# Two units of an input projection as three fp32r products, with the low parts made by GpSimd

**Profile.** One profiled execution on the slowest core, in us unless ns is written; L12 is line 12 of the kernel. 1 busy time (PEld: TensorE's weight loads), 2 busy tenths in 40 slices (PEclk: granted clock), 3 DMA queues, 4 the chain that ended last, 5 costly groups with the idle time before them and its releaser, 6 DMA issues.

```text
span 1767.5 us, 25325 instructions
## 1 busy us (share of the span) xinstructions
PE 1697.7 (96%) x10200; PEld 991.9 (56%) x10200; DVE 963.9 (55%) x1193; ACT 393.3 (22%) x513; POOL 0.8 (0%) x5
## 2 busy tenths in 40 slices
PE   4999999999999999999999999999899999999996
PEld 3888557877777777786444444443344443444442
DVE  5464958867778688556343434343435343434344
ACT  3001024433333333435212112121101010101001
POOL 0000000000000000000000000000000000000000
PEclk9999999999999999999999999999999999999999
DMA  9999548979879788744999999999999999999996
GB/s 369 387 381 338 180 154 314 351 287 352 339 276 360 290 333 341 292 187 156 414 429 428 429 428 428 428 428 429 427 428 428 428 430 428 428 428 430 429 428 291
DMA packets 109973, 642.02 MB, mean 363 GB/s; under 512 B 6115, under 2 KB 6243, under 8 KB 74211
## 3 DMA queue, kind: packets, MB, share of 16 engines
q1 hardware_dynamic: 109490, 639.17, 89.3%
q0 software_dynamic: 144, 1.70, 0.2%
q10 hardware_dynamic: 290, 0.46, 0.1%
HBM read 639.21 MB, written 2.10 MB: 363 GB/s over the span
## 4 chain that ended last, share of the span: by engine, by line
PE 69%; DMA 26%; DVE 2%; issue 1%; DVEq 1%; ACT 0%; SPq 0%; ACTq 0%
DMA ring<-in_exp_w 24%; PE ps L996 15%; PE ps L626 8%; PE ps L721 6%; PE ps L723 6%; PE ps L722 6%; PE ps L939 6%; PE ps L683 5%; PE ps L639 3%; PE ps L917 2%; PE ps L794 2%; PE ps L796 2%; PE ps L795 2%; PE ps L966 1%; DMA r_b<-in_ada_w 1%
## 5 line engine op out<-in xcount | busy, mean ns | idle before, releaser
L996 PE MATMUL ps<-ring 128*64 128x512 f32 x1968 | 447.5, 596 | 14.5 <-DMA ring<-in_exp_w 14.2
L996 PEld LDWEIGHTS ps<-ring 128*64 128x64 f32 x1968 | 136.7, 137 | 281.0 <-issue 262.7
L1835 DVE SCALAR_TENSOR_TENSOR r_h<-ps,stat,r_h 128x1024 f32<-128x1024 f32 x124 | 153.6, 1279 | 132.3 <-PE ps L966 132.3
L1794 DVE TENSOR_TENSOR r_c<-ps,scale 128x512 f32<-128x512 f32 x64 | 44.3, 691 | 309.9 <-PE ps L917 300.7
L722 PE MATMUL ps<-g_lo,h_hi 128*128 128x512 f32 x512 | 199.4, 389 | 0.0
L721 PE MATMUL ps<-mix_hi,h_hi 128*128 128x512 f32 x384 | 156.6, 408 | 0.0
L1204 ACT ACTIVATE mix_hi<-ring 128x1024 fp32r<-128x1024 f32 x96 | 101.5, 1061 | 222.3 <-PE ps L723 222.3
L723 PE MATMUL ps<-mix_hi,h_lo 128*128 128x512 f32 x384 | 149.6, 390 | 0.0
L626 PE MATMUL ps<-r_h,ring 128*128 128x256 f32 x640 | 141.8, 385 | 1.3 <-ACT r_h L1150 1.3
L1354 ACT ACTIVATE y_hi<-ring 128x512 fp32r<-128x512 f32 x62 | 38.1, 630 | 468.9 <-DVE ring L1822 468.9
L1545 DVE SCALAR_TENSOR_TENSOR r_m<-ring,col,r_m 128x2048 f32<-128x2048 f32 x53 | 124.3, 2346 | 32.3 <-DMA ring<-in_ada_w 32.3
(11 more groups left out here) (281 smaller groups left out, 1726.8 us busy)
## 6 DMA issues: line engine op xcount, KB each, us to landing
ring<-in_exp_w SPq DMA_DIRECT2D x159, 2048.0 KB, 22.6
ring<-in_w_in SPq DMA_DIRECT2D x36, 2048.0 KB, 10.1
ring<-in_ada_w SPq DMA_DIRECT2D x70, 1024.0 KB, 8.3
r_b<-in_exp_w SPq DMA_DIRECT2D x32, 2048.0 KB, 24.1
ring<-in_w_in SPq DMA_DIRECT2D x20, 1024.0 KB, 14.3
r_b<-in_ada_w SPq DMA_DIRECT2D x16, 1024.0 KB, 10.8
ring<-in_w_o SPq DMA_DIRECT2D x8, 2048.0 KB, 9.5
ring<-in_branch_w SPq DMA_DIRECT2D x6, 2048.0 KB, 8.7
```

Source lines behind the costliest of these rows:

```text
L996: last = mm(ps[m * NWIN:(m + 1) * NWIN, 2, :], xe[:, k, :], w[:, o:o + F], start=(k == 0), stop=(k == KT - 1))
L1835: V.scalar_tensor_tensor(out=x1n, in0=ps[:, (6, 4)[t]:(6, 4)[t] + 2, :].rearrange("p b n -> p (b n)"), scalar=tok_w[:, t:t + 1], in1=x1n, ...
```

**Starting point.**

| what | value |
|---|---|
| time, median of 3 runs (lowest to highest) | 1767.01 us (1766.88 to 1769.71) |
| the profiled execution: its own time, its span | 1769.37 us, 1767.5 us |
| mean granted TensorE clock | 0.992 of full speed |
| TensorE busy, weight loads busy | 1697.7 us (96%), 991.9 us |
| VectorE busy, ScalarE busy, GpSimd busy | 963.9 us, 393.3 us, 0.8 us |
| HBM read, mean rate over the span | 639.21 MB, 363 GB/s |

**Computes.**

```python
mod = c @ ada_w[l] + ada_b[l]
sh1, sc1, gt1, sh2, sc2, gt2 = jnp.split(mod, 6, axis=-1)
h = modulate(rmsnorm(x, norm1_g[l]), sh1, sc1)
u = h @ w_in[l]                                   # (256, 2048) @ (2048, 11776)
y_a = pool_mixer(u[..., OFF_A:OFF_B], ...)        # unit 6: 512 columns, pooling
y_b = conformer_conv(u[..., OFF_B:OFF_C], ...)    # depthwise convolution over 31 positions
y_c = short_conv(u[..., OFF_C:OFF_D], ...)
y_d = fourier_mixer(u[..., OFF_D:OFF_G], ...)     # unit 5: 512 columns, 2-D DFT
gates = jax.nn.sigmoid(u[..., OFF_G:]).reshape(b, s, N_BRANCH, d)
merged = (gates[:, :, 0] * y_a + gates[:, :, 1] * y_b
          + gates[:, :, 2] * y_c + gates[:, :, 3] * y_d)
x = x + gt1[:, None, :] * (merged @ w_o[l])
...                                               # rmsnorm, router, experts, final rmsnorm
```

**Change tried.** Units 5 and 6 are computed in three fp32r products each, in 16 pieces of 128x1024 weights (two row blocks). ScalarE copies each piece to one of two buffers `u_hi`, GpSimd subtracts to get the low part in place of the weights, TensorE multiplies. ScalarE splits `h` in four parts instead of one, and GpSimd, not VectorE, makes the four low parts of `h`; it may begin when the head is done, since they overwrite `h`. Units 5 and 6 wait for these parts, which the gate units did before.

```diff
+        u_hi = [at(f"u_hi{i}", [P, 1024], F32R, o) for i, o in enumerate((131072, 131072 + 3072 * 4))]
...
@@ gpsimd
+            def h_low(i):
+                pool.wait_ge(h_split, i + 1)
+                nc.gpsimd.tensor_tensor(h_lo[:, 4 * i:4 * i + 4, :], hT[:, 4 * i:4 * i + 4, :],
+                                        h_hi[:, 4 * i:4 * i + 4, :].bitcast(F32), ALU.subtract).then_inc(h_parts, 1)
+
+            def unit_low(x):
+                pool.wait_ge(u_hi_done, x + 1)
+                o = slice(x % 4 * 1024, (x % 4 + 1) * 1024)
+                q = (Q_UNIT + x // 4) % W_SLOTS
+                nc.gpsimd.tensor_tensor(g_lo[:, q, o], slot(q)[:, o], u_hi[x % 2][:, :].bitcast(F32), ALU.subtract
+                                        ).then_inc(u_lo_done, 1)
+
+            pool.wait_ge(head_used, 4 * HEAD)
+            for i in range(4):
+                h_low(i)
+                unit_low(2 * i)
+                unit_low(2 * i + 1)
+            for x in range(8, 16):
+                unit_low(x)
@@ tensor, unit_N
-                    q = Q_UNIT + 2 * (n - HEAD) + half
-                    pe.wait_ge(w_in_sem[q % W_SLOTS], w_count(q))
-                    w = slot(q % W_SLOTS).rearrange("p (k n) -> p k n", k=8)
-                    for kk in range(8):
-                        k = 8 * half + kk
-                        for t in range(TT):
-                            last = mm(ps[:, u_bank(n) + t, :], hT[:, k, t * P:(t + 1) * P], w[:, kk, :],
-                                      start=(k == 0), stop=(k == KT - 1))
-                    last.then_inc(w_used, 1)
+                    for i in range(4):
+                        x = 8 * (n - HEAD) + 4 * half + i
+                        pe.wait_ge(u_lo_done, x + 1)
+                        if n == HEAD and i % 2 == 0:
+                            pe.wait_ge(h_parts, 2 * half + i // 2 + 1)
+                        hi = u_hi[x % 2][:, :]
+                        lo = g_lo[:, (Q_UNIT + x // 4) % W_SLOTS, i * 1024:(i + 1) * 1024]
+                        for kk in range(2):
+                            k = 8 * half + 2 * i + kk
+                            cols = slice(kk * MIX, (kk + 1) * MIX)
+                            for t in range(TT):
+                                bank = ps[:, u_bank(n) + t, :]
+                                h = h_hi[:, k, t * P:(t + 1) * P]
+                                mm(bank, h, hi[:, cols], start=(k == 0), stop=False)
+                                mm(bank, h, lo[:, cols], start=False, stop=False)
+                                last = mm(bank, h_lo[:, k, t * P:(t + 1) * P], hi[:, cols], start=False,
+                                          stop=(k == KT - 1))
+                        last.then_inc(unit_used, 1)
@@ scalar
-            A(h_hi[:, :, :], hT, ACT.Copy).then_inc(h_split, 1)
-            act.wait_ge(w_used, 2)
+            def unit_high(x):
+                q = Q_UNIT + x // 4
+                if x % 4 == 0:
+                    act.wait_ge(w_in_sem[q % W_SLOTS], w_count(q))
+                if x > 1:
+                    act.wait_ge(unit_used, x - 1)
+                A(u_hi[x % 2][:, :], slot(q % W_SLOTS)[:, x % 4 * 1024:(x % 4 + 1) * 1024], ACT.Copy).then_inc(u_hi_done, 1)
+
+            for i in range(4):
+                A(h_hi[:, 4 * i:4 * i + 4, :], hT[:, 4 * i:4 * i + 4, :], ACT.Copy).then_inc(h_split, 1)
+                if i == 0:
+                    unit_high(0)
+                    unit_high(1)
+            for x in range(2, 10):
+                unit_high(x)
+            act.wait_ge(unit_used, 8)
             act.wait_ge(v_ready, 1)
             A(tmp[0], ps[:, 0:2, :], ACT.Copy).then_inc(unit_saved, 1)
+            for x in range(10, 16):
+                unit_high(x)
...
@@ vector
-            v.wait_ge(h_split, 1)
-            for i in range(2):
-                V.tensor_tensor(h_lo[:, 4 * i:4 * i + 4, :], hT[:, 4 * i:4 * i + 4, :],
-                                h_hi[:, 4 * i:4 * i + 4, :].bitcast(F32), ALU.subtract).then_inc(h_parts, 1)
...
-            v.wait_ge(w_used, 4)
-            for i in range(2, 4):
-                V.tensor_tensor(h_lo[:, 4 * i:4 * i + 4, :], hT[:, 4 * i:4 * i + 4, :],
-                                h_hi[:, 4 * i:4 * i + 4, :].bitcast(F32), ALU.subtract).then_inc(h_parts, 1)
```

More of the change, by code:

```diff
@@ L239, in build @@
         w_in_sem = [sem(f"w_in_sem{i}") for i in range(W_SLOTS)]
-        w_used = sem("w_used")
+        u_hi_done = sem("u_hi_done")
+        u_lo_done = sem("u_lo_done")
+        unit_used = sem("unit_used")
         h_split = sem("h_split")
@@ L450, in gate_w @@
                 if x < W_SLOTS and g == 0:
-                    sp.wait_ge(w_used, q - 7)
+                    sp.wait_ge(unit_used, 4 * (q - 7))
                 else:
@@ L715, in gate_unit @@
                         k = 2 * i + kk
-                        if j == 0 and g == 0 and k % 4 == 0:
-                            pe.wait_ge(h_parts, k // 4 + 1)
                         cols = slice(kk * MIX, (kk + 1) * MIX)
@@ L1169, in _ @@
             A(pq[:, :, 0:S], brT[:, 1, :, :], ACT.Square).then_inc(ln_step, 1)
-            act.wait_ge(w_used, 4)
+            act.wait_ge(unit_used, 16)
             A(tmp[1], ps[:, 4:6, :], ACT.Copy).then_inc(unit_saved, 1)
```

**After the run.** The edit cost 2.3% of the run time.

| | before | after |
|---|---|---|
| time, median (lowest to highest) | 1767.2 us (1766.88 to 1769.71), 4 runs | 1809.75 us (1808.73 to 1810.36), 4 runs |
| ratio, 95% interval | | 1.0233 (1.0222 to 1.0245) |
| the profiled execution: its own time, its span | 1769.37 us, 1767.5 us | 1808.73 us, 1806.9 us |
| mean granted TensorE clock | 0.992 | 0.981 |
| TensorE, VectorE, ScalarE, GpSimd busy | 1697.7, 963.9, 393.3, 0.8 us | 1687.6, 976.7, 410.1, 86.6 us |

The change costs 42.5 us. TensorE has 10.1 us less work and the launch is 2.3% longer.

What follows compares the result with a forecast made beforehand. TensorE was taken to bound this stretch. The loop spends nearly all of the 11.4 us matmul gain, about 0; strict turns at SBUF add 31 us, taken as 26 for partial overlap: 1793 us, range 1767 to 1808.

Steps and rivals of the forecast that it cites:

- The matmuls: Units 5 and 6 on TensorE: three fp32r terms at 0.68 us replace 0.858 us a product, removing 11.4 us.
- GpSimd's price: GpSimd's subtraction in units 5 and 6: assumed 2.4 us, twice VectorE's 1.22 us, as no row prices it.
- The loop: Units 5 and 6: copy, subtraction and matmuls take 3.1 us a piece, unit 5 3.6, spending nearly the whole gain.
- the collision: Convolution beside units 5 and 6: VectorE and GpSimd hold each other up at SBUF, costing 26 us.
- strict turns: Convolution and GpSimd's 20 subtractions come one after the other; unit 6 ends near 275 us instead of 244, 31 us more.
- partial overlap gives less: Convolution beside GpSimd: some overlap lowers the 31 us of strict turns to 26 us.
- The same sum, its second half: Units 5 and 6, rest of the strict-turns sum: GpSimd's 48 us of subtractions, then a last piece of 2.7 us.
- The path: End of the convolution gates TensorE's sums, at 228.8 us in the kernel before.

**Why the prediction was wrong.**

The forecast was 1793 us, 26 us slower; the measured loss is 42.5 us, to 1809.75. The direction and the place were right; the size, and the way in which the two engines meet, were not.

- **The matmuls.** 64 products at 0.858 us become 64 triples at 0.68 us, 11.4 us less. TensorE's busy time in the whole profile fell by 10.1 us. It buys nothing, because TensorE waits for the low parts.
- **GpSimd's price.** No row of before had it; twice VectorE's 1.22 us was assumed. The 16 subtractions of weights have a mean of 2.44 us and run at 2.40 where nothing disturbs them. This held. The Trainium skill, GPSIMD Engine Reference, "Performance versus the Vector engine", states 4.5 us for twice the elements, from which 2.25 us was estimated; the measurement is a little above it.
- **The loop.** It was said that copy, subtraction and matmuls with two buffers give 3.1 us a piece against 3.43 before, unit 5 3.6 us a piece after a start of two subtractions, and that this spends the gain, about 0 us. Added up as said (4.8 + 8 x 3.6 + 8 x 3.1 = 58.4 us against 54.9) it is already 3.5 us slower. In the changed kernel two pieces take 6.7 us (GpSimd's starts 256.27 and 262.98), 3.36 us a piece: in a cycle of two pieces the chain shows some 0.25 us between the engines, and 3.0 us of matmuls instead of 2.72, as the first matmul behind a wait takes 0.5 us. With the lockout taken away (the convolution's second input read from PSUM) the change was 5.7 us slower than the kernel before with the same edit, 1772.68 against 1766.98 us, of which 4.8 us is the start of unit 5 behind two subtractions (186.4 to 191.2). "About 0" was off by 5.7 us.
- **The step that failed: the collision.** The prediction let GpSimd and the convolution take strict turns, added up 36.5 us of convolution, 48 us of GpSimd and 2.7 us for the last piece, 87.2 us from the head's end where the kernel before took 56.7, made it 31 us, and then took off 5 us since "partial overlap gives less". There were no turns during the convolution, and nothing overlapped. GpSimd's first subtraction took 38.65 us, until 2.2 us after the last of the convolution's back-to-back operations, and the convolution itself was not stretched (47.58 us against 47.59). All 20 subtractions were done only after it. The turns came later: beside GpSimd, the 12 operations of the short convolution took 18.6 us instead of 4.4.
- **The same sum, its second half.** Up to the start of unit 5 the sum gives 36.5 + 4.8 = 41.3 us, and 41.1 were measured; this came out by the order "one after the other" and not by the turns: in a run where turns were brought about by a forced pause, unit 5 started 4.8 us after the head. That the two add up alike is luck. Behind it the sum packs GpSimd's other 18 subtractions and the last piece tight, 45.9 us, and drops the loop that the prediction had itself set up. Measured were 57.7 us, and this 11.8 us is the larger part of the miss. The first 10 of the 18 took 27.5 us where the sum had 24, and the last 8 with the last piece 30.3 us where it had 21.9: GpSimd waits 0.3 to 2.1 us for ScalarE's copy before each of these 8, 8.1 us in all, because the copy waits until TensorE has used one of the two buffers. The sum that would have hit the measurement: 41.1 us of wait, and 57.7 us in place of 56.7, so 42.1 us.
- **The path.** It was said that the convolution's end gates TensorE. It ended at 222.69 us and the sums that need it began at 271.21: TensorE waited for GpSimd's low parts, at the start of unit 5 and in every cycle behind it.

The main cause of the measured 42.5 us is thus GpSimd's lockout from SBUF during the depthwise convolution: with the convolution's second input taken from PSUM, and the stream as dense as before (92 operations in 36.12 us), the same GpSimd operation took 2.35 us and 37 of the 42.5 us were gone. The rest, 5.7 us, is the late start and the pace of the loop. That run leaves the accumulation of 23 of the 31 taps out, and its control, the kernel before with the same edit, took 1766.98 us, as long as the kernel before (ratio 0.9997, 0.9987 to 1.0006).

The Trainium skill, SBUF — State Buffer, "Who interferes with whom", states that a VectorE instruction with two SBUF inputs contends with a GpSimd instruction that reads SBUF, that the ports the two share are locked exclusively, and that issue order decides who blocks. The runs agree: 38.65 us with two SBUF inputs beside it, 2.35 us with one. The prediction read from "contends" that the engines alternate; the trace shows that 92 operations one behind another acted as one long holder. Turns exist: with one pause forced into the convolution, VectorE's operations took 2.58 us each and GpSimd's 2.5. There GpSimd came back in after a pause of its own of 1.40 us, and was locked out again after one of 3.37 us, until the convolution's end: that subtraction took 29.6 us. That kernel took 1804.59 us, still about 2% slower.

The fall of TensorE's clock to half during its 41 us of idle time is not a cause: with 46 matmuls filling the wait the granted clock stayed full and the time was 1809.3 us against 1809.75.

What stays open: what decides, between two back-to-back VectorE operations, whether a waiting GpSimd gets in; and whether the change without any collision could win. In the run without the lockout the short convolution still collided at the end (its 8 two-input operations took 7.50 us instead of 3.25), and more high buffers, which might shorten the 3.36 us a piece, were not tried.

**What to carry to other kernels.**

An idle GpSimd is not free beside a busy VectorE: ask first what VectorE does in those microseconds, and whether its operations read two tensors from SBUF back to back. If so, reckon with a GpSimd operation that waits for the whole stream, put its work where VectorE reads from PSUM or waits, or let one of VectorE's inputs come from PSUM. In a double-buffered loop over three engines, add the hand-overs (here 0.5 us a cycle of two pieces) before comparing it with the loop that it replaces, and keep the loop's pace in every other sum: the work of one engine, packed tight, is only a lower bound.

**What the runs showed of the hardware.**

- A stream of VectorE operations, one every 0.40 us (scalar_tensor_tensor, two SBUF inputs, 128x256 fp32, 120 in 47.58 us), held a GpSimd subtraction for 36 us without being slowed itself. With one input in PSUM the two ran side by side at full speed, 2.35 us for the subtraction and 36.12 us for 92 operations.
- Once GpSimd had been let in and had its next subtraction queued, it let in about one VectorE operation each (15 beside 11 of its own, in the run with one forced pause), and most of these showed 2.58 us instead of 0.47. The same turns, without any forced pause, stand in the changed kernel behind the convolution.
- After a GpSimd pause of 1.40 us the turns went on; after one of 3.37 us, in the same stream, the next subtraction took 29.6 us.
- In the records such a blocked operation looks busy, not waiting: GpSimd shows 86.6 us busy for about 49 us of work (48.9 us in the run without the lockout), and the chain of waits puts the lockout down to GpSimd.
- A tensor_scalar with one SBUF input was held up too: 4 of 128x256 took 6.83 us beside GpSimd and 1.14 us without it.
